# Up projection matmuls ordered four high then four low, and a last down block that goes by token tile

## The edit

In the up projection the four 512-column matmuls of a row tile (four column tiles, four banks) are issued in a row, and then the four 256-column ones into the same banks. The sums and the number of instructions are the same.

The last down block first multiplies rows 0 to 255 of the block for all four column groups and both token tiles, and then rows 256 to 511 for token tile 0 and its four column groups, then for token tile 1. Each bank signals its end by itself (`y2_done`). The tail works on token tile 0 first: squares, gain, mean, root and reciprocal of that tile, residual in two pieces of 1024 columns, two stores; then the same for token tile 1. Five semaphores are new.

```diff
@@ -386,11 +391,11 @@
                     sp.dma_start(stage[:, n, :, :],
                                  down[:, bass.ds(kb * KB, KB), n * NC:(n + 1) * NC]).then_inc(loaded[n], 16)
             for t in range(T):
-                for n in range(4):
-                    sp.wait_ge(out_ready, 4 * t + n + 1)
-                    sp.dma_start(out[0, t * P:(t + 1) * P, n * NC:(n + 1) * NC],
-                                 y_gain[:, t, n * NC:(n + 1) * NC]).then_inc(stored, 16)
-            sp.wait_ge(stored, 16 * 4 * T)
+                for half in range(2):
+                    sp.wait_ge(out_ready, 2 * t + half + 1)
+                    sp.dma_start(out[0, t * P:(t + 1) * P, half * D // 2:(half + 1) * D // 2],
+                                 y_gain[:, t, half * D // 2:(half + 1) * D // 2]).then_inc(stored, 16)
+            sp.wait_ge(stored, 16 * 2 * T)
 
 
         @block.gpsimd
@@ -702,6 +707,7 @@
                         for ct in range(4):
                             pe.matmul(ps[:, 4 * parity + ct, :], w_high[:, h % 4, k, ct * P:(ct + 1) * P], lhs[:, kt, :],
                                       start=kt == 0, stop=False)
+                        for ct in range(4):
                             last = pe.matmul(ps[:, 4 * parity + ct, 0:SEQ], w_low[:, h % 4, k, ct * P:(ct + 1) * P],
                                              lhs[:, kt, 0:SEQ], start=False, stop=kt == KT - 1)
                     last.then_inc(used, 1)
@@ -749,7 +755,33 @@
                 down_step(2 * i + 1, 1)
                 down_step(2 * i + 2, 0)
             down_step(DOWNS - 2, 1)
-            down_step(DOWNS - 1, 0, final=True)
+
+
+            def last_part(n, t, slot, half, stop):
+
+                for k in range(2):
+                    kk = 2 * half + k
+                    acc = ps[:, 2 * n + t, :]
+                    hi = g_lhs[:, 0, kk, t * P:(t + 1) * P]
+                    lo = g_lhs[:, 0, kk, SEQ + t * P:SEQ + (t + 1) * P]
+                    pe.matmul(acc, hi, w_high[:, slot, k, :], start=False, stop=False)
+                    pe.matmul(acc, hi, w_low[:, slot, k, :], start=False, stop=False)
+                    last = pe.matmul(acc, lo, w_high[:, slot, k, :], start=False, stop=stop and k == 1)
+                return last
+
+            for n in range(4):
+                if n == 0:
+                    pe.wait_ge(g_split, 2 * (DOWNS - 1) + 1)
+                pe.wait_ge(split_ready, 8 * (G_DOWN + DOWNS - 1) + n + 1)
+                for t in range(T):
+                    last = last_part(n, t, n, 0, False)
+                last.then_inc(used, 1)
+            pe.wait_ge(g_split, 2 * (DOWNS - 1) + 2)
+            for t in range(T):
+                for n in range(4):
+                    if t == 0:
+                        pe.wait_ge(split_ready, 8 * (G_DOWN + DOWNS - 1) + 4 + n + 1)
+                    last_part(n, t, n, 1, True).then_inc(y2_done, 1)
 
 
         @block.scalar
@@ -1071,17 +1103,24 @@
             group(G_DOWN + DOWNS - 2, down_side(DOWNS - 2, 1), down_loads(DOWNS - 2))
             act.wait_ge(root_loaded, 1)
             load_root_table()
-            group(G_DOWN + DOWNS - 1, None, down_loads(DOWNS - 1))
-            for n in range(4):
-                act.wait_ge(used, 8 * (G_DOWN + DOWNS - 1) + 2 * n + 2)
-                for t in range(T):
-                    wait(act, y2_squared, 2 * n + t)
-                    if n == 3 and t == 1:
-                        act.wait_ge(y2_gained, 7)
+            G_LAST = G_DOWN + DOWNS - 1
+            for half in range(2):
+                for n in range(4):
+                    i = 8 * G_LAST + 4 * half + n
+                    if half == 0:
+                        act.wait_ge(loaded[n], 16 * down_loads(DOWNS - 1))
+                    act.wait_ge(used, i - 3)
+                    act.activation(w_high[:, n, :, :], stage[:, n, 2 * half:2 * half + 2, :], ACT.Copy
+                                   ).then_inc(high_ready, 1)
+            for t in range(T):
+                for n in range(4):
+                    i = 4 * t + n
+                    act.wait_ge(y2_done, i + 1)
+                    wait(act, y2_squared, i)
                     act.activation(gT[:, 0:2, :].rearrange("p k n -> p (k n)"), ps[:, 2 * n + t, :], ACT.Square,
-                                   accum_out=squares[:, t, n:n + 1]
-                                   ).then_inc(y2_squared, 1)
-            root_of_norm(3)
+                                   accum_out=squares[:, t, n:n + 1]).then_inc(y2_squared, 1)
+                act.wait_ge(y2_mean, t + 1)
+                act.activation(rstd[:, t:t + 1], rstd[:, t:t + 1], ACT.Sqrt).then_inc(y2_root, 1)
 
 
         @block.vector
@@ -1546,24 +1585,37 @@
                 group(G_DOWN + 2 * i + 1, down_side(2 * i + 1, 1))
                 group(G_DOWN + 2 * i + 2, down_side(2 * i + 2, 0))
             group(G_DOWN + DOWNS - 2, down_side(DOWNS - 2, 1))
-            group(G_DOWN + DOWNS - 1)
+            G_LAST = G_DOWN + DOWNS - 1
+            for half in range(2):
+                for n in range(4):
+                    dve.wait_ge(high_ready, 8 * G_LAST + 4 * half + n + 1)
+                    dve.tensor_tensor(w_low[:, n, :, :], stage[:, n, 2 * half:2 * half + 2, :],
+                                      w_high[:, n, :, :].bitcast(F32), ALU.subtract).then_inc(split_ready, 1)
             dve.wait_ge(g_ready, UPS)
-            for n in range(4):
-                dve.wait_ge(used, 8 * (G_DOWN + DOWNS - 1) + 2 * n + 2)
-                if n == 0:
-                    dve.wait_ge(gain_ready, 5)
-                for t in range(T) if n < 3 else (1, 0):
-                    if n < 3 or t == 0:
-                        dve.wait_ge(y2_squared, 2 * n + t + 1)
-                    dve.tensor_tensor(y_gain[:, t, n * NC:(n + 1) * NC], ps[:, 2 * n + t, :],
-                                      gain_b[:, n * NC:(n + 1) * NC], ALU.mult).then_inc(y2_gained, 1)
-            dve.wait_ge(y2_squared, 8)
-            rstd_of(3, 4)
-            dve.wait_ge(y2_gained, 8)
+            dve.wait_ge(gain_ready, 5)
+            def y2_gain(t, n):
+
+                dve.wait_ge(y2_squared, 4 * t + n + 1)
+                dve.tensor_tensor(y_gain[:, t, n * NC:(n + 1) * NC], ps[:, 2 * n + t, :],
+                                  gain_b[:, n * NC:(n + 1) * NC], ALU.mult).then_inc(y2_gained, 1)
+
             for t in range(T):
-                for n in range(4):
-                    o = y_gain[:, t, n * NC:(n + 1) * NC]
-                    dve.scalar_tensor_tensor(out=o, in0=o, scalar=rstd[:, t:t + 1], in1=x_sb[:, t, n * NC:(n + 1) * NC],
+                for n in range(3):
+                    y2_gain(t, n)
+                dve.wait_ge(y2_squared, 4 * t + 4)
+                dve.tensor_reduce(mean_sq[:, t:t + 1], squares[:, t, :], AX.X, ALU.add).then_inc(y2_summed, 1)
+                dve.wait_ge(y2_summed, t + 1)
+                dve.tensor_scalar(rstd[:, t:t + 1], mean_sq[:, t:t + 1], 1.0 / D, NORM_EPS, ALU.mult, ALU.add
+                                  ).then_inc(y2_mean, 1)
+                y2_gain(t, 3)
+                dve.wait_ge(y2_root, t + 1)
+                dve.reciprocal(rstd[:, t:t + 1], rstd[:, t:t + 1]).then_inc(y2_inv, 1)
+                dve.wait_ge(y2_inv, t + 1)
+                dve.wait_ge(y2_gained, 4 * t + 4)
+                for half in range(2):
+                    o = y_gain[:, t, half * D // 2:(half + 1) * D // 2]
+                    dve.scalar_tensor_tensor(out=o, in0=o, scalar=rstd[:, t:t + 1],
+                                             in1=x_sb[:, t, half * D // 2:(half + 1) * D // 2],
                                              op0=ALU.mult, op1=ALU.add).then_inc(out_ready, 1)
```

More of the change, by code:

```diff
@@ L286, in hybrid_block @@
         g_split = sem("g_split")
+        y2_done = sem("y2_done")
+        y2_summed = sem("y2_summed")
+        y2_mean = sem("y2_mean")
+        y2_root = sem("y2_root")
+        y2_inv = sem("y2_inv")
         y2_squared = sem("y2_squared")
```

## The program it belongs to

```python
def rms_norm(x, w):
    xf = x.astype(jnp.float32)
    y = xf * lax.rsqrt(jnp.mean(xf * xf, axis=-1, keepdims=True) + NORM_EPS)
    return (y * w.astype(jnp.float32)).astype(x.dtype)

def conv_ffn(u, w_up, conv_w, conv_b, w_down):
    S = u.shape[1]
    h = u @ w_up                                   # (256, 2048) @ (2048, 11264)
    hp = jnp.pad(h, ((0, 0), (CONV_WIDTH - 1, 0), (0, 0)))
    h = sum(hp[:, i:i + S] * conv_w[i] for i in range(CONV_WIDTH)) + conv_b
    a, b = jnp.split(h, 2, axis=-1)
    return (jax.nn.silu(a) * b) @ w_down           # (256, 5632) @ (5632, 2048)

...
        u = rms_norm(x, ffn_norm_pre[l]) * (1.0 + sc2) + sh2
        y = conv_ffn(u, ffn_w_up[l], ffn_conv_w[l], ffn_conv_b[l], ffn_w_down[l])
        x = x + (1.0 + g2) * rms_norm(y, ffn_norm_post[l])
    return x
```

## The kernel as it stood

| what | before |
|---|---|
| median of the timed runs | 1903.84 us |
| the profiled execution | 1903.79 us, span 1902.1 us |
| PE busy | 1826.3 us (96%) |
| DVE busy | 1330.4 us (70%) |
| ACT busy | 856.7 us (45%) |
| matmuls of 512 columns in the up projection (L703) | 1408 |
| matmuls of 256 columns in the up projection (L705) | 1408 |
| matmuls of the down projection (L742, L743, L744) | 352 each |

### Its profile

How to read it: one execution, slowest core, us unless ns; L and a number is a source line. 1 busy time by engine, 2 the same in 40 slices (tenths; PEclk the granted TensorE clock), 3 DMA queues, 4 the chain that set the end, 5 groups by cost and what they waited for, 6 DMA issues and landing times.

```text
span 1902.1 us, 25236 instructions
## 1 busy us (share of the span) xinstructions
PE 1826.3 (96%) x8856; PEld 1537.0 (81%) x8856; DVE 1330.4 (70%) x1960; ACT 856.7 (45%) x984; POOL 100.9 (5%) x141
## 2 busy tenths in 40 slices
PE   3869999999999999999999988999999999999997
PEld 3658887888888888888888877888888888888886
DVE  6997877867676767678766666776667777754555
ACT  4214444444445445444444546444444444444443
POOL 0000111111111111111000000000000000000000
PEclk9879999999999999999999998999999999999999
DMA  9997777787778777788655653555555555555552
GB/s 354 360 353 261 242 256 265 240 270 256 253 248 280 248 263 251 265 280 289 242 181 188 229 177 124 187 183 192 177 193 181 186 189 178 193 191 190 198 195 92
DMA packets 247407, 432.63 MB, mean 227 GB/s; under 512 B 9413, under 2 KB 100213, under 8 KB 246705
## 3 DMA queue, kind: packets, MB, share of 16 engines
q1 hardware_dynamic: 227552, 360.77, 57.4%
q0 software_dynamic: 18688, 67.33, 9.4%
q10 hardware_dynamic: 1104, 3.70, 0.5%
HBM read 429.66 MB, written 2.10 MB: 227 GB/s over the span
## 4 chain that ended last, share of the span: by engine, by line
PE 88%; DVE 6%; DMA 3%; issue 2%; ACT 1%; SPq 0%; DVEq 0%; POOLq 0%; ACTq 0%
PE ps L703 17%; PE ps L429 15%; PE ps L431 15%; PE ps L430 15%; PE ps L705 9%; PE ps L742 4%; PE ps L744 4%; PE ps L743 4%; DVE ada_acc L1164 3%; DMA ada_ring<-in_ada_w 2%; DMA ada_first<-in_ada_w 1%; PE ps L451 1%; DVE w_low L1091 1%; DVE ada_acc L1117 1%; PE ps L483 1%
## 5 line engine op out<-in xcount | busy, mean ns | idle before, releaser
L762 ACT ACTIVATE w_high<-stage 128x1024 fp32r<-128x1024 f32 x616 | 651.1, 1061 | 888.1 <-PE ps L431 497.5
L1091 DVE TENSOR_TENSOR w_low<-stage,w_high 128x1024 fp32r<-128x1024 f32 x616 | 751.9, 1222 | 357.1 <-ACT w_high L762 356.2
L429 PE MATMUL ps<-w_high,lhs 128*128 128x512 f32 x1408 | 560.7, 398 | 12.1 <-DVE lhs L1128 10.8
L431 PE MATMUL ps<-w_high,lhs 128*128 128x512 f32 x1408 | 552.7, 393 | 0.0
L430 PE MATMUL ps<-w_low,lhs 128*128 128x512 f32 x1408 | 552.4, 392 | 0.0
L703 PE MATMUL ps<-lhs,w_high 128*128 128x512 f32 x1408 | 500.3, 400 | 2.2 <-issue 2.2
L705 PE MATMUL ps<-lhs,w_low 128*128 128x256 f32 x1408 | 396.4, 282 | 0.0
L1117 DVE SCALAR_TENSOR_TENSOR ada_acc<-ada_ring,c_act,ada_acc 128x256 f32<-128x256 f32 x480 | 230.7, 481 | 137.3 <-DMA ada_ring<-in_ada_w 133.8
L429 PEld LDWEIGHTS ps<-w_high,lhs 128*128 128x128 f32 x1408 | 267.5, 190 | 67.4 <-DVE lhs L1128 11.1
L703 PEld LDWEIGHTS ps<-lhs,w_high 128*128 128x128 f32 x1408 | 265.7, 189 | 68.7 <-issue 2.5
L431 PEld LDWEIGHTS ps<-w_high,lhs 128*128 128x128 f32 x1408 | 266.8, 189 | 57.0
(11 more groups left out here) (168 smaller groups left out, 765.0 us busy)
## 6 DMA issues: line engine op xcount, KB each, us to landing
stage<-in_w_in SPq DMA_DIRECT2D x128, 1024.0 KB, 6.2
stage<-in_ffn_w_up SPq DMA_DIRECT2D x176, 512.0 KB, 4.3
ada_ring<-in_ada_w POOLq DMA_DIRECT2D x128, 512.0 KB, 6.4
stage<-in_ffn_w_down SPq DMA_DIRECT2D x44, 1024.0 KB, 5.0
ada_first<-in_ada_w SPq DMA_DIRECT2D x32, 1024.0 KB, 12.5
stage<-in_ret_w_o SPq DMA_DIRECT2D x16, 1024.0 KB, 5.2
stage<-in_moba_w_o SPq DMA_DIRECT2D x16, 1024.0 KB, 4.9
stage<-in_w_out SPq DMA_DIRECT2D x16, 1024.0 KB, 5.0
```

What stands on the lines that cost most here:

```text
L429: pe.matmul(acc, hi, w_high[:, slot, k, :], start=kt == 0, stop=False)
L431: last = pe.matmul(acc, lo, w_high[:, slot, k, :], start=False, stop=kt == KT - 1)
L762: act.activation(w_high[:, h % 4, :, :], stage[:, slot, 2 * (h % 2):2 * (h % 2) + 2, :], ACT.Copy).then_inc(high_ready, 1)
L1091: dve.tensor_tensor(w_low[:, h % 4, :, :], stage[:, slot, 2 * (h % 2):2 * (h % 2) + 2, :], w_high[:, h % 4, :, :].bitcast(F32), ALU.subtra ...
```

## Expected

The prediction took TensorE, full in the up projection, to set the time there. From 1903.8 us it took 20 for the matmul order and 2 for the tail: 1882 us, range 1873 to 1903 us.

## Measured

The edit hardly moved the run time (-0.28%).

The changed kernel takes 1900.99 us, the median of 20 runs, against 1907.69 us before, the median of 20 runs; the ratio is 0.9972, with a 95% interval of 0.9961 to 0.9983. That is 0.28% faster, about 5.3 us, where 22 us had been forecast. The two medians lie 6.7 us apart; the text goes by the ratio and its interval.

The account below looks back on a forecast made before the run.

Parts of the forecast that it names:

- The tail: End after the last matmul: half of the 5.39 us residual leaves, VectorE late, last store larger; gain 2 us.
- the pace of the matmuls when equal ones stand in a row: Up projection: four long matmuls at 0.226 us and four short at 0.11 take 1.344 us, against 1.41.
- switches between widths: Up projection: eight switches between long and short per row tile become two; if one still costs something, about 1.36 us.
- The way to the other side: Up projection: weight load holds short matmuls at 0.15 us, row tile 1.50 us, kernel about 1934 us; slower: chance 0.05.

## Afterwards

### Why the prediction was wrong

**What the outcome is made of.** The kernel became 0.28% faster (ratio 0.9972, 0.9961 to 0.9983), and in its trace two stages are shorter, each by a little. The tail by token tile shortened the end after the last matmul's start from 10.9 to 7.8 us. The order of four and four shortened the up projection from 503.2 to 499.3 us. TensorE was full there before and after; a row tile of eight matmuls went from 1.413 to 1.403 us. The main cause of the miss is in that last pair of numbers: the forecast had 20 us for 352 row tiles, 0.057 us each; 0.010 came, which is 3.5 us.

**The step that failed: the pace of the matmuls when equal ones stand in a row.** The forecast for a row tile was four long matmuls (512 columns) at 0.226 us and four short ones (256 columns) at 0.11, 1.344 us. As the mean distance of starts over the up projection (1205 to 1645 us), the long ones went from 0.236 to 0.232 us and the short ones from 0.117 to 0.1185. So of the 0.059 us by which the row tile was missed, 0.034 lie on the short ones, which did not get shorter at all, and 0.025 on the long ones. In a kernel with runs of eight in place of four, eight short ones take 0.95 us, 0.119 for one.

The 0.11 came from a stream in the attention, and that stream is of another kind. What was read there as two long and two short matmuls in turn is, in the kernel, one product of 256 and one of 128 columns in turn, in float32, and each stands in the trace as two records. A record of 256 columns takes 0.22 us there, and one of 128 columns 0.11; in the up projection, in float32r and at the same granted clock of 1.00, 256 columns take 0.119. So neither number could be carried over: the 0.22 is not that of 512 columns, and the 0.11 not that of 256.

Nor can a short one be taken by its columns alone. With the low part of this up projection cut to 128 columns, its one run took only 10 us less than the changed kernel, and the row tile went from 1.403 to 1.365 us. Half the columns were gone, and a short one still cost the row tile about 0.115 us (an estimate with the long ones at 0.227). In that trace the weight loads follow each other every 0.11 us in the short stretch, and short matmuls beside each other come every 0.113; that the loads set this pace is argued from it, as no run took them away. At 256 columns the 0.119 to 0.120 us are just above that, and neither four nor eight in a row brought them lower.

**The Trainium skill beside this.** The page "TensorE: Matmul & The Clock Gate" says under "LDWEIGHTS (loading the stationary operand)" that a load costs its columns divided by 1.2, in ns, which is 107 ns for 128 columns. The trace of the kernel with the low part cut to 128 columns agrees roughly: the loads start about 0.11 us apart there. The same page says under "Back-to-back issue gap" that the gap of an isolated matmul of N columns is N/2.4 + 2.5 ns at full clock, which is 216 ns for 512 columns and 109 ns for 256, and that at 512 columns this is too much for a stream of weight loads and matmuls. The streams here differ, at full clock: 227 ns in the down projection and 119 ns for eight short ones in a row. The measurement decides, and it is some 10 ns above the formula at both widths.

**The second part of that step: switches between widths.** The prediction held that long and short in turn lose time at each switch, and that four and four would win it back. That switches cost something is right, but it is little. At 0.2267 us for a long matmul (the last block's pace) and 0.120 us for a short one, a row tile without any loss would take 4 x 0.2267 + 4 x 0.120 = 1.387 us, so 0.026 us of the old 1.413 could be won in all. Four and four won 0.010 of it. Eight and eight won 0.007 more (1.396 us; the up projection 497.1 us, and 497.4 us in the old kernel with this order alone). The loss does not go with the number of switches: 0.026 us for four returns to the long ones in a row tile, 0.016 for one, 0.009 for one in two row tiles. So a single return costs 0.007, 0.016 and 0.018 us, more after a longer run, and a quarter of the switches does not save three quarters of the loss. Why the loss goes this way is not shown. The prediction's own error is plain here: it had put 1.34 to 1.36 us for a row tile, below what its matmuls take with no loss at all.

**The tail: right in kind, low in size.** The forecast was 2 us, since VectorE would come late to token tile 1 and the last store would be larger. The trace shows 3.1 us: -0.8 for one square on the path instead of two, +0.2 for a product with the gain before the reciprocal, -2.9 for a residual of 2.48 us instead of 5.39 (two pieces of 1024 columns at 1.24 us each, where eight of 512 took 0.67), +0.4 for the last store. With the tail alone it was 2.5 us, where the end behind the residual took 3.7 us instead of 3.1. VectorE did fall behind, but it was through with its three products at 1889.15 us, just before the last square ended at 1889.23, so the lateness cost nothing. The forecast had charged a microsecond for it, and had left out the second square (0.8 us) and the wider pieces (half of 5.39 would have been 2.7, not 2.9).

**The way to the other side.** A short matmul held at 0.15 us by its weight load, which would have made the kernel slower, did not come about: with 256 columns a short one comes every 0.119 us, and with 128 columns, where the load counts most, neighbours still came every 0.113 us.

**What the totals do not settle.** The trace gives the order 3.2 to 3.9 us in each of three executions with four and four. But with that order as the only change, the timed kernel came out at 1.0015 (0.9994 to 1.0035) and, in a second set, at 1.0001 (0.9979 to 1.0022) of before, where 0.998 was expected. With the tail alone it was 0.9991 (0.9969 to 1.0013), with eight and eight alone 0.9981 (0.9959 to 1.0003). Put together, the 24 executions with four and four alone average 1906.4 us and the 72 of the kernel before 1905.9 us: 0.6 us more, give or take 1.6, where the stage by itself would make it some 3 us less. So bad luck in one set does not explain it, and as far as the timed runs show, four and four alone made the kernel no faster.

Where the time goes again stays open. The stages ahead of the change are the same instructions, and they move by more than the effect: one and the same kernel began its up projection at 1152.1 and at 1156.8 us. A part of that are waits of TensorE for tiles that VectorE writes: between 200 and 1100 us they come to 1.5 us in the trace of before, to 2.6 and 5.9 us in the two traces of four and four alone, and to 4.9 us with the tail alone, where the order is the old one. One trace of each kernel cannot say whether the order adds to them on average. The stage's own length is shown, the gain of the order in the total is not.

### What to carry to other kernels

Where TensorE is full, work out first what a stream of each of its shapes costs with no loss, from rows of the very same shape and type, and forecast no gain beyond the gap to that sum: here it was 0.026 us of 1.413. A pace borrowed from another shape or number type says little: here the same 256 columns took 0.22 us in one stream and 0.119 in another. Effects of some 3 us in a kernel whose runs lie between 1897 and 1915 us are read from the length of the changed stage, but a shorter stage is not yet a faster kernel: that takes enough timed runs of the change alone. A tail that can be split, so that half of it runs under the last matmuls and fewer and wider pieces are left, shortened the end of the traces by 2.5 to 3.1 us.

### What the runs showed of the hardware that was not expected

- At full clock and with nothing to wait for, a 512-column float32r matmul with its own weight load came every 0.227 us in the down projection but every 0.230 to 0.232 us on average in the up projection behind short ones, and this repeated in the runs of four and four and of eight and eight.
- Cutting a short matmul from 256 to 128 columns took only 0.009 us for each of them off the row tile (1.403 to 1.365 us). In the 128-column trace the weight loads of the short stretch start 0.11 us apart; the four short ones and the long one behind them take 0.68 us, 4 x 0.113 + 0.227.
- VectorE's residual operation took 0.67 us for 512 columns and 1.24 us for 1024 (5.39 us for eight, 2.48 us for two), so about 0.1 us of each is not columns (an estimate that takes the rest as proportional to them).
- The part of the kernel ahead of the up projection took from 1148.7 to 1156.8 us in eight traces, with the same instructions there.
